# Modulation products and router logits in four column strips of TensorE, with the upper two strips copied by ScalarE and added by VectorE

## The chip, the cores and the metric

The kernel runs on one core of a Trainium2 chip. The metric is device time in microseconds from the start to the end of one execution; lower is better. Five engines work from queues of their own and meet at semaphores: TensorE (PE; its weight loads are shown as PEld), VectorE (DVE), ScalarE (ACT), GpSimd (POOL) and SyncE (SP), which issues most of the transfers from HBM.

## The reference, cut to what matters

Two layers of a hybrid diffusion trunk on 512 latent tokens and 256 context tokens of width 1024, all in float32. Layer 0 has attention, layer 1 gated linear attention; each is followed by a routed mixture of 16 experts. Every sub-layer begins with a norm whose result is scaled and shifted by vectors made from a condition, one for the latent and one for the context:

```python
m  = jnp.split((silu(c)     @ ada_w[layer] + ada_b[layer])[:, None, :], 6, axis=-1)
mc = jnp.split((silu(c_ctx) @ ada_w[layer] + ada_b[layer])[:, None, :], 6, axis=-1)
u  = rms_norm(h, norm1_g[layer]) * (1 + m[1]) + m[0]      # and so on for m[2] to m[5]
...
aff = softmax((u @ w_router), axis=-1)                    # 16 experts
gate, idx = lax.top_k(aff.transpose(0, 2, 1), cap)
```

The products with `ada_w` (1024 x 6144 per layer) are the modulation products, and `u @ w_router` gives the router logits. These two are what the change touches.

## The kernel before, in words

The program is written out by hand, engine by engine, in 15 phases with a meeting of the engines between them: the first norm, the input projection, the attention, the output projection, the norm and routing of layer 0, its experts, then the same for layer 1 with the linear attention.

**Modulation chunks.** The 6144 columns of one layer are 12 chunks of 512. The two conditions are two columns of a stationary tile `SC` of 128 x 32 (the other 30 are zero), and a chunk is a sum over 8 blocks of 128 rows: 8 matrix products of 512 columns, two TensorE instructions each. The even blocks go to partitions 0 to 31 of bank 7 and the odd ones to partitions 32 to 63, two column strips of the array, so that the result comes as two partial sums, in rows 0 and 1 and in rows 32 and 33. ScalarE copies these 34 rows to `ADA_ROWS` (line 1721). Two chunks make one vector of 1024; TensorE then turns it (line 622, eight transposes) and VectorE adds the partial sums and the bias (lines 1186 and 1188), and makes the scale for a norm (line 1192). TensorE starts a chunk only when the rows of the chunk before are in `ADA_ROWS` (`ada_s.rows`), and a vector's first chunk only when the columns of the vector before are done (`ada_s.cols`). Each chunk's weights are 2 MB in a slot of the ring, which its last product frees for the next load.

**Where the chunks run.** `ada_at` says at which place each chunk and each turn is done, and each engine calls `ada(place)` there. Four chunks come ahead of the first norm; eight follow every second unit of the input projection (a unit is 128 tokens by 512 columns, line 874, followed by the turning of the heads of the unit before, line 862); four are cut into four pieces of two products each (line 965), one piece per step of the attention loop, which goes over 16 wide pairs of heads, 8 context pairs and 24 pairs of the second head group; two are in the routing of layer 0, four behind the experts of layer 0, and two in the routing of layer 1.

**Router logits.** In the norm ahead of a routing the logits of each tile of 128 tokens are 8 products (line 639) in the same two strips, `RWP` of 128 x 32 against 128 columns. ScalarE copies 48 rows (line 1762), and a product with a selection matrix over these 48 rows adds the two halves and turns them (line 648).

**Routing.** VectorE finds the 64 largest of each expert's row in 8 rounds of three operations (lines 1269 to 1271). Behind the seventh round (`r == CAP_L // 8 - 2`) it does the column sums of the modulation vector whose chunks TensorE and ScalarE have worked on meanwhile. In layer 0 TensorE makes the gate rows (line 675) ahead of the chunks, and ScalarE copies them (line 1997) ahead of the chunks' rows; in layer 1 the chunks come first, and the gate rows wait for the column sums.

Of the kernel before, what the change touches and what calls it, by code (L numbers as in the profile page):

```python
# [34 lines left out]
P = 128  # L35
# [11 lines left out]
E = 16  # L47
# [7 lines left out]
SLOT = 4096  # L55
ADA_W, ADA_R = 32, 34


# [39 lines left out]
def build(nc, A, out, stop=None):  # L98
    ctx = ExitStack()
    with ctx:  # L100
# [162 lines left out]

        ada_s = group("ada", "product", "rows", "turned", "cols")
        norm_s = dict(zip(((0, 0), (0, 1), (1, 0), (1, 1)), uses(
# [72 lines left out]
        for what, l, i in ada_steps(1, range(2)):  # L338
            for piece in range(4 if what == "chunk" else 1):
                at = ada_rest.pop(0)  # L340
                ada_pieces.append((at, what, l, i, piece))
            ada_at[(3, at)] = [(what, l, i)]
# [257 lines left out]
        def _(pe):  # L600
            mm = nc.tensor.matmul

            def ada(where):

                for what, l, i in ada_at.get(where, ()):
                    if what == "chunk":
# [6 lines left out]
                        for k in range(KD):  # L613
                            half = (k % 2) * ADA_W
                            last = mm(bank(7)[half:half + ADA_W, :], SC[:, k, :], slot(("ada", l, i))[:, k, :],  # L615
                                      start=(k < 2), stop=(k >= KD - 2))
                        last.then_inc(ada_s.product, 1)
# [8 lines left out]
            def norm_turn(l, w, tiles):  # L626
# [4 lines left out]
                def logits(t):  # L631
                    pe.wait_ge(s.evac_act, s.n.evac_act + t + 1)
                    pe.wait_ge(s.evac_dve, s.n.evac_dve + t + 1)
                    r = rt[l]
                    if t >= 2:
                        pe.wait_ge(r.part_out, r.n.part_out + t - 1)
                    for k in range(KD):
                        half = (k % 2) * ADA_W
                        last = mm(bank(5 + t % 2)[half:half + ADA_W, 0:P], RWP[:, k, :], UT[:, k, t * P:(t + 1) * P],
                                  start=(k < 2), stop=(k >= KD - 2))  # L640
                    last.then_inc(r.part, 1)

                def regroup(t):
# [3 lines left out]
                    pe.wait_ge(r.part_out, r.n.part_out + t + 1)  # L647
                    last = mm(bank(4)[:, t * E:(t + 1) * E], LROW[0:48, t % 2, :], CONST[0:48, C_SEL:C_SEL + E],
                              start=True, stop=True)
# [299 lines left out]
            def ada_piece(i):  # L949

                for at, what, l, c, piece in ada_pieces:
# [6 lines left out]
                    if piece == 0:  # L958
                        wait_full(pe, ("ada", l, c))
                        pe.wait_ge(ada_s.rows, g)  # L960
                        if g % 2 == 0:
                            pe.wait_ge(ada_s.cols, g // 2)
                    for k in (2 * piece, 2 * piece + 1):
                        half = (k % 2) * ADA_W
                        last = mm(bank(7)[half:half + ADA_W, :], SC[:, k, :], slot(("ada", l, c))[:, k, :],
                                  start=(k < 2), stop=(k >= KD - 2))
                    if piece == 3:
                        last.then_inc(ada_s.product, 1)
                        pe.drain().then_inc(free(("ada", l, c)), 1)
# [207 lines left out]
        def _(dve):  # L1177
            v = nc.vector

            def ada(where):  # L1180

                for what, l, i in ada_at.get(where, ()):
                    if what == "turn":
                        dve.wait_ge(ada_s.turned, 6 * l + i + 1)
# [57 lines left out]
            def route(l, tiles):  # L1242
# [24 lines left out]
                for r in range(CAP_L // 8):  # L1267
# [3 lines left out]
                    dve_after(v.match_replace(affT[0:48], g8, affT[0:48], -2.0))  # L1271
                    if r == CAP_L // 8 - 2:
                        ada(("route", l, 2))

# [436 lines left out]
        def _(act):  # L1711
            a = nc.scalar.activation

            def ada(where):

                for what, l, i in ada_at.get(where, ()):
                    if what == "chunk":
                        act.wait_ge(ada_s.product, 12 * l + i + 1)
                        if i % 2 == 0 and (l, i) != (0, 0):
                            act.wait_ge(ada_s.turned, 6 * l + i // 2)  # L1720
                        a(ADA_ROWS[:, (i % 2) * BW:(i % 2 + 1) * BW], bank(7)[0:ADA_R, :], ACT.Copy).then_inc(ada_s.rows, 1)

# [35 lines left out]
            def evac_part(l, t):  # L1758

                r = rt[l]  # L1760
                act.wait_ge(r.part, r.n.part + t + 1)
                a(LROW[0:48, t % 2, :], bank(5 + t % 2)[0:48, 0:P], ACT.Copy).then_inc(r.part_out, 1)

# [551 lines left out]
```

## Time and profile before

| what | value |
|---|---|
| median of 3 runs | 2260.93 us (2256.16 to 2261.87) |
| the profiled execution | 2263.17 us, its span from first to last instruction 2261.1 us |
| TensorE busy (matrix products) | 1946.2 us, 86% of the span |
| VectorE busy | 1085.2 us, 48% |
| ScalarE busy | 903.1 us, 40% |
| DMA | 527 MB, mean 233 GB/s over the span |
| modulation products (lines 615 and 965) | 20 chunks whole, 4 in pieces |

Busy shares are means over stages that have different limits, so each stage is read by itself. Times in the rows are microseconds from the start of the span, and the duration follows the start; `x16` is the number of instructions merged in the row; "idle before" with its releaser says how long the engine stood still and what ended that.

### The profile page before, as it was taken

Reading aid. Unit: us, or ns where it says so; the run is one execution under the profiler, and the core shown is the slowest. Engines: PE = TensorE matmul, PEld = TensorE weight load, DVE = VectorE, ACT = ScalarE, POOL = GpSimd, SP = SyncE. Lnnn points to the kernel's source line nnn. Section 1 sums busy time; section 2 is a strip of 40 time slices with the busy share of each in tenths; the row PEclk is TensorE's granted clock in tenths of the full one; section 3 lists DMA queues with packets and bytes.
Section 4 is the critical chain, followed back from the end, with each engine's and each line's share of the span. In section 5 each row is a group of like instructions: output and inputs, shape, how many; then the busy total and the mean of one; then the engine's idle time right before and its main releaser. Section 6 shows DMA issues by size and latency. Waiting matters only on the chain. (4 is left out here: it accounts for less than half of the span.)

```text
span 2261.1 us, 25265 instructions
## 1 busy us (share of the span) xinstructions
PE 1946.2 (86%) x8984; PEld 1107.6 (49%) x8984; DVE 1085.2 (48%) x1745; ACT 903.1 (40%) x1488; POOL 230.0 (10%) x240
## 2 busy tenths in 40 slices
PE   3999989889869999999999599878895977787776
PEld 1444466564446676766766276655443322222221
DVE  1542246671369999999998323427615101100110
ACT  2221236561247888888886424623202100000000
POOL 2000010000000222222221000010001001000100
PEclk9999999999979999999999699998997999999998
DMA  9333301303358999999996520110208999999996
GB/s 313 84 112 112 132 36 38 113 10 140 130 219 334 361 385 376 371 382 368 387 370 227 200 75 30 45 38 1 89 24 344 383 404 403 408 410 405 404 412 254
DMA packets 80038, 527.32 MB, mean 233 GB/s; under 512 B 7042, under 2 KB 8097, under 8 KB 55393
## 3 DMA queue, kind: packets, MB, share of 16 engines
q1 hardware_dynamic: 67504, 488.65, 55.3%
q0 software_dynamic: 10960, 36.86, 6.0%
q10 hardware_dynamic: 1504, 0.87, 0.1%
q8 instruction: 45, 0.74, 0.1%
q14 instruction: 25, 0.20, 0.0%
HBM read 505.39 MB, written 20.99 MB: 233 GB/s over the span
## 5 line engine op out<-in xcount | busy, mean ns | idle before, releaser
L1338 DVE TENSOR_TENSOR WSPLIT<-RING,WSPLIT 128x1024 fp32r<-128x1024 f32 x384 | 448.4, 1218 | 37.4 <-ACT WSPLIT L1797 36.0
L1797 ACT ACTIVATE WSPLIT<-RING 128x1024 fp32r<-128x1024 f32 x384 | 399.3, 1061 | 97.2 <-PE PS L737 88.2
L737 PE MATMUL PS<-WSPLIT,XSPLIT 128*96 128x512 f32 x1536 | 368.2, 397 | 7.6 <-issue 4.4
L787 PE MATMUL PS<-RING,XR 128*64 128x512 f32 x1024 | 252.8, 647 | 78.5 <-DMA RING<-in_moe_w_up 38.3
L737 PEld LDWEIGHTS PS<-WSPLIT,XSPLIT 128*96 128x96 f32 x1536 | 246.5, 163 | 116.7 <-DVE WSPLIT L1338 9.7
L787 PEld LDWEIGHTS PS<-RING,XR 128*64 128x64 f32 x1024 | 74.4, 147 | 245.8 <-issue 131.3
L874 PE MATMUL PS<-RING,UT 128*128 128x512 f32 (+1 forms) x480 | 191.2, 552 | 3.7 <-issue 1.9
L737 PE MATMUL PS<-WSPLIT,HSPLIT 128*96 128x512 f32 x768 | 185.2, 397 | 4.3 <-DVE WSPLIT L1338 4.3
L1391 DVE TENSOR_TENSOR XR<-XR,PS 128x512 f32<-128x512 f32 x16 | 11.0, 687 | 318.0 <-PE PS L787 318.0
L737 PEld LDWEIGHTS PS<-WSPLIT,HSPLIT 128*96 128x96 f32 x768 | 123.5, 162 | 63.2 <-DVE WSPLIT L1338 7.0
L790 PE MATMUL PS<-RING,XR 128*64 128x512 f32 x512 | 121.3, 618 | 24.4 <-DMA RING<-in_moe_w_down 24.3
L874 PEld LDWEIGHTS PS<-RING,UT 128*128 128x128 f32 x480 | 89.2, 190 | 95.5 <-issue 90.6
L1025 PE MATMUL PS<-WPART,UHIGH 128*128 128x512 f32 x320 | 105.8, 412 | 6.9 <-ACT RING L2060 5.0
L615 PE MATMUL PS<-RING,SC 128*32 128x512 f32 x320 | 81.1, 653 | 35.0 <-DMA VCOL<-in_norm_g 26.1
L2205 POOL DMA_INDIRECT residual<-XR,IDXS x16 | 73.4, 4590 | 282.1 <-DVE XR L1326 282.1
L1831 ACT ACTIVATE XR<-PS,MCOL,ACOL 128x64 f32<-128x64 f32 x68 | 21.9, 402 | 177.5 <-PE PS L804 177.5
L1384 DVE SCALAR_TENSOR_TENSOR XR<-PS,GCUR,MROW 64x512 f32<-64x512 f32 x32 | 24.0, 749 | 128.6 <-PE PS L790 128.3
L1590 DVE TENSOR_TENSOR WPART<-RING,WPART 128x512 fp32r<-128x512 f32 x48 | 32.8, 691 | 107.7 <-ACT WPART L2072 107.4
L790 PEld LDWEIGHTS PS<-RING,XR 128*64 128x64 f32 x512 | 35.3, 140 | 98.0 <-issue 60.9
L692 PE MATMUL PS<-RING,UT 128*128 128x512 f32 x192 | 82.6, 592 | 0.0
L1436 DVE TENSOR_REDUCE STAT<-XR 128x8 f32<-128x512 f32 x24 | 16.5, 686 | 132.6 <-ACT XR L1909 132.6
L1498 DVE TENSOR_REDUCE STAT<-PS 128x1 f32<-128x768 f32 (+2 forms) x96 | 63.2, 686 | 34.9 <-PE PS L905 33.8
(258 smaller groups left out, 2434.7 us busy)
## 6 DMA issues: line engine op xcount, KB each, us to landing
RING<-in_moe_w_gate SPq DMA_DIRECT2D x64, 2048.0 KB, 12.9
RING<-in_moe_w_up SPq DMA_DIRECT2D x64, 2048.0 KB, 13.6
RING<-in_moe_w_down SPq DMA_DIRECT2D x64, 2048.0 KB, 11.1
RING<-in_ada_w SPq DMA_DIRECT2D x24, 2048.0 KB, 13.4
RING<-in_gla_w_in SPq DMA_DIRECT2D x6, 2048.0 KB, 8.1
RING<-in_attn_w_in SPq DMA_DIRECT2D x4, 2048.0 KB, 8.1
xhat<-XR POOLq DMA_DIRECT2D x10, 512.0 KB, 16.4
RING<-in_gla_w_out SPq DMA_DIRECT2D x2, 2048.0 KB, 10.6
```

Source lines behind the costliest of these rows:

```text
L615: last = mm(bank(7)[half:half + ADA_W, :], SC[:, k, :], slot(("ada", l, i))[:, k, :], start=(k < 2), stop=(k >= KD - 2))
L692: last = mm(bank(2 * (t % 2) + n), MIXT[:, k, t * P:(t + 1) * P], wv[:, k % 4, n * BW:(n + 1) * BW], start=(k == 0), stop=(k == KD - 1))
L737: last = mm(bank(out + nn)[0:NPAD, :], X[:, x_part, kk, :], w[:, w_part, nn * BW:(nn + 1) * BW], start=(kk == 0 and x_part + w_part == 0), ...
L787: last = mm(o.rearrange("p (x k) -> p x k", k=4), X, w.rearrange("p (x k) -> p x k", k=KD)[:, :, 4 * nn:4 * nn + 4], start=(kk == 0), stop ...
L790: last = mm(o, X, w[:, nn * BW:(nn + 1) * BW], start=(kk == 0), stop=(kk == KD - 1))
L874: last = mm(bank(u % 4)[:, 0:w], UT[:, k, t * P:(t + 1) * P], slot(("win", c))[:, k, 0:w], start=(k == 0), stop=(k == KD - 1))
L1025: last = mm(out, at, by, start=(k == 0 and n == 0), stop=(k == KD - 1 and n == 2))
L1338: v.tensor_tensor(w[:, 1], RING[:, sl, k * D:(k + 1) * D], w[:, 0].bitcast(F32), ALU.subtract).then_inc(slot_free[sl] if k == 3 else s.low, 1)
L1498: v.tensor_reduce(SM[:, at:at + 1], sc, X_AXIS, ALU.max, negate=True).then_inc(att.negmax, 1)
L1590: v.tensor_tensor(WPART[:, g_ % 4, 1, :], slot(("gla", c))[:, k, :], WPART[:, g_ % 4, 0, :].bitcast(F32), ALU.subtract).then_inc(ft.wlo, 1)
L1797: a(WSPLIT[:, buffer_of(e, i), 0], RING[:, sl, k * D:(k + 1) * D], ACT.Copy).then_inc(s.high, 1)
L2205: pool.indirect_dma_start(ACC[l], bass.IndirectOffsetOnAxis(IDXS[0:n, 0:1], 0), Y[0:n, :], None, compute_op=ALU.add).then_inc(s.scattered, 16)
```

## The change

All modulation products and router logits use four column strips instead of two: block k goes to partitions 32 * (k % 4). The result comes as four partial sums. For the modulation, ScalarE copies the upper two strips (rows 64 to 97 of the bank) to `ADA_ROWS`, and VectorE adds the lower two (rows 0 to 33) onto them; only this add now signals `rows`. The turning and the column sums stay as they are. In the attention a chunk has two pieces of four products instead of four pieces of two, so that the later chunks and turns move to earlier steps. In the routing VectorE visits the two chunks behind the third and the fifth round, and the column sums stay behind the seventh. The logits' copy and regrouping go over 112 rows.

```diff
-        ada_s = group("ada", "product", "rows", "turned", "cols")
+        ada_s = group("ada", "product", "upper", "rows", "turned", "cols")
...
-            for piece in range(4 if what == "chunk" else 1):
+            for piece in range(2 if what == "chunk" else 1):
...
-                            half = (k % 2) * ADA_W
-                            last = mm(bank(7)[half:half + ADA_W, :], SC[:, k, :], slot(("ada", l, i))[:, k, :],
-                                      start=(k < 2), stop=(k >= KD - 2))
+                            strip = (k % 4) * ADA_W
+                            last = mm(bank(7)[strip:strip + ADA_W, :], SC[:, k, :], slot(("ada", l, i))[:, k, :],
+                                      start=(k < 4), stop=(k >= KD - 4))
...
-                        half = (k % 2) * ADA_W
-                        last = mm(bank(5 + t % 2)[half:half + ADA_W, 0:P], RWP[:, k, :], UT[:, k, t * P:(t + 1) * P],
-                                  start=(k < 2), stop=(k >= KD - 2))
+                        strip = (k % 4) * ADA_W
+                        last = mm(bank(5 + t % 2)[strip:strip + ADA_W, 0:P], RWP[:, k, :], UT[:, k, t * P:(t + 1) * P],
+                                  start=(k < 4), stop=(k >= KD - 4))
...
-                    last = mm(bank(4)[:, t * E:(t + 1) * E], LROW[0:48, t % 2, :], CONST[0:48, C_SEL:C_SEL + E],
+                    last = mm(bank(4)[:, t * E:(t + 1) * E], LROW[0:112, t % 2, :], CONST[0:112, C_SEL:C_SEL + E],
...
-                    for k in (2 * piece, 2 * piece + 1):
+                    for k in range(4 * piece, 4 * piece + 4):
...
+                    if what == "chunk":
+                        half = ADA_ROWS[:, (i % 2) * BW:(i % 2 + 1) * BW]
+                        dve.wait_ge(ada_s.upper, 12 * l + i + 1)
+                        v.tensor_tensor(half, bank(7)[0:ADA_R, :], half, ALU.add).then_inc(ada_s.rows, 1)
...
-                    if r == CAP_L // 8 - 2:
-                        ada(("route", l, 2))
+                    if r in (2, 4, 6):
+                        ada(("route", l, r // 2 - 1))
...
-                        a(ADA_ROWS[:, (i % 2) * BW:(i % 2 + 1) * BW], bank(7)[0:ADA_R, :], ACT.Copy).then_inc(ada_s.rows, 1)
+                        a(ADA_ROWS[:, (i % 2) * BW:(i % 2 + 1) * BW], bank(7)[ADA_HIGH:ADA_HIGH + ADA_R, :], ACT.Copy).then_inc(ada_s.upper, 1)
...
-                a(LROW[0:48, t % 2, :], bank(5 + t % 2)[0:48, 0:P], ACT.Copy).then_inc(r.part_out, 1)
+                a(LROW[0:112, t % 2, :], bank(5 + t % 2)[0:112, 0:P], ACT.Copy).then_inc(r.part_out, 1)
```

## Rows read from the trace of the kernel before

**Rows 1.** Stretches: length, busy PE, PEld, DVE, ACT, POOL, clock, DMA share, GB/s.
```profile
46.00:50.00 4.00, 3.34 (x8) 0.85 (x10) 0.45 (x3) 0.00 (x0) 0.00 (x0) 0.50 1.05 400
...
69.80:307.00 237.20, 233.65 (x726) 110.55 (x726) 72.74 (x191) 42.95 (x118) 4.21 (x8) 1.00 0.32 107
...
397.00:432.00 35.00, 31.77 (x256) 17.78 (x256) 19.07 (x57) 17.51 (x59) 0.00 (x0) 1.00 0.50 127
```

**Rows 2.** Groups by line and shape, input projection: busy us, mean ns, idle before.
```profile
L874 PE MATMUL PS<-RING,UT 128*128 128x512 f32 x384 | 169.6, 595 | 3.7 <-issue 1.9 <-ACTq L223 1.7
...
L1443 DVE TENSOR_TENSOR XR<-PS,STAT 128x512 f32<-128x512 f32 x24 | 16.6, 692 | 6.6 <-ACT STAT L1921 6.6
```

**Rows 3.** Timeline of one chunk in the input projection.
```profile
84.26 0.14 PEld L615 LDWEIGHTS PS<-RING,SC 128*32 128x32 f32 x4 [0.17 <-issue]
84.26 3.63 PE L615 MATMUL PS<-RING,SC 128*32 128x512 f32 x16
...
84.72 0.12 PEld L615 LDWEIGHTS PS<-RING,SC 128*32 128x32 f32 x2 [0.31 <-issue]
...
87.94 0.59 ACT L1721 ACTIVATE MROW<-PS 34x512 f32<-34x512 f32 x1 [1.60 <-PE PS L615]
```

**Rows 4.** Timeline ahead of the first norm.
```profile
26.11 6.30 PE L615 MATMUL PS<-RING,SC 128*32 128x512 f32 x16 [26.11 <-DMA VCOL<-in_norm_g]
...
32.94 1.04 ACT L1869 ACTIVATE XR<-H 128x1024 f32<-128x1024 f32 x1
...
33.18 3.63 PE L615 MATMUL PS<-RING,SC 128*32 128x512 f32 x16 [0.77 <-ACT MROW L1721]
...
42.04 4.07 DVE L1411 TENSOR_SCALAR XR<-H,STAT 128x1024 f32<-128x1024 f32 x6 [1.09 <-ACT STAT L1735]
...
42.54 1.09 PE L622 MATMUL PS<-CONST,MROW 34*128 34x34 f32 x8 [5.73 <-ACT MROW L1721]
...
46.66 6.27 PE L615 MATMUL PS<-RING,SC 128*32 128x512 f32 x16 [3.03 <-DVE MCOL L1188]
...
59.52 0.17 DVE L1192 SCALAR_TENSOR_TENSOR ACOL<-MCOL,VCOL 128x16 f32<-128x16 f32 x1
```

**Rows 5.** Timeline in the norm of layer 0's routing: logits of one tile.
```profile
620.80 1.07 PE L639 MATMUL PS<-UT,XR 128*32 128x128 f32 x16
```

**Rows 6.** Timeline in the wide pairs of the attention: TensorE, then ScalarE's copy.
```profile
335.51 1.13 PE L907 MATMUL PS<-RING 64*128 64x512 f32 x4
...
341.50 1.13 PE L907 MATMUL PS<-RING 64*128 64x512 f32 x4
...
346.50 1.13 PE L907 MATMUL PS<-RING 64*128 64x512 f32 x4
...
352.68 1.13 PE L907 MATMUL PS<-RING 64*128 64x512 f32 x4
...
354.17 1.09 PE L931 MATMUL PS<-CONST,XR 128*128 128x128 f32 x8
...
352.61 0.59 ACT L1721 ACTIVATE MROW<-PS 34x512 f32<-34x512 f32 x1 [0.71 <-PE PS L965]
```

**Rows 7.** Timeline of the routing of layer 0.
```profile
633.72 4.08 ACT L1997 ACTIVATE MROW<-PS 64x1024 f32<-64x1024 f32 x2 [8.28 <-PE PS L675]
...
636.10 0.69 DVE L1269 MAX8 XR<-XR 48x8 f32<-48x512 f32 x1
...
637.97 0.59 ACT L1721 ACTIVATE MROW<-PS 34x512 f32<-34x512 f32 x1 [0.17 <-ACT MROW L1997]
...
645.27 0.17 DVE L1186 TENSOR_TENSOR MCOL<-PS,VCOL 128x16 f32<-128x16 f32 x1
```

**Rows 8.** Chain that ended last, routing of layer 1: start, duration, what.
```profile
1722.34 0.70 DVE XR L1269
...
1731.93 5.20 PE PS L675 x32
```

**Rows 9.** Timeline behind the experts of layer 0.
```profile
1263.49 0.59 ACT L1721 ACTIVATE MROW<-PS 34x512 f32<-34x512 f32 x1
```

More of the change, by code:

```diff
@@ L56 @@
 ADA_W, ADA_R = 32, 34
+ADA_HIGH = 2 * ADA_W
 C_ID, C_ROPE, C_MASKF, C_MASKB, C_RESET = 0, 128, 128 + LT * 128, 256 + LT * 128, 384 + LT * 128
@@ L962, in ada_piece @@
                             pe.wait_ge(ada_s.cols, g // 2)
-                    for k in (2 * piece, 2 * piece + 1):
[L964 to L967, printed above, removed]
+                    for k in range(4 * piece, 4 * piece + 4):
+                        strip = (k % 4) * ADA_W
+                        last = mm(bank(7)[strip:strip + ADA_W, :], SC[:, k, :], slot(("ada", l, c))[:, k, :],
+                                  start=(k < 4), stop=(k >= KD - 4))
+                    if piece == 1:
                         last.then_inc(ada_s.product, 1)
```

## The prediction

> **What bounds the kernel now.** I read the stage table first (busy time of each engine by stretch), then for each stage that holds a touched instruction the timeline and the list of groups, last the chain of waits. The change touches 24 chunks of the modulation product (4 ahead of the first norm, 8 in the input projection, 4 in the attention, 2 in each routing, 4 behind the experts of layer 0) and the router logits of two norms. What a shorter chunk or a longer hand-over is worth differs by stage.
>
> In the input projection TensorE is the bound: busy 233.7 of 237.2 us, VectorE 72.7 [rows 1]. Its 512-column products take 169.6 us for 384 instructions, 0.44 us each [rows 2]. A chunk has 16 instructions of the same 512 columns and takes 3.63 us [rows 3], 0.22 us plus a tail of about 0.2: its two strips stream at the same time, in 8 rounds of 0.43 us. The weight loads of a round come as a pair of 0.12 us behind 0.31 us of idleness, once per 0.43 us [rows 3]: they lie under the round before. ScalarE's copy of a chunk takes 0.59 us.
>
> Ahead of the first norm the engines wait in turn for one another [rows 4]; in the routings VectorE's rounds of maxima are on the path, by the chain of waits.
>
> **The change part by part. A chunk.** Four strips make 4 rounds of 0.43 us, 1.72 instead of 3.44: 1.72 us less at the 2.4 GHz level, twice that at 1.2 GHz, where a chunk takes 6.3 us [rows 4]. No row shows four strips. Bounds: nothing saved, or all of 1.72. Instructions would start every 0.107 us; the logits already start 16 in 1.07 us, 0.067 each [rows 5], and the four loads at a chunk's start take 0.14 us [rows 3], a third of a round. I take 1.72. VectorE's new add of 34x512 reads PSUM and SBUF; the nearest row, with the same operands, takes 0.69 us for 128x512 [rows 2], with the hand-over 0.73.
>
> The Trainium skill, "TensorE: Matmul & The Clock Gate", Part 3 (Packing small matmuls), speaks against it twice. It says that weight loads run under matmuls in flight only where the row groups differ; these strips share all their rows, yet the loads of two strips are hidden here [rows 3], so the trace disagrees at two strips. It also gives 3.07x measured for four row tiles, not 4x; by that figure a chunk, 6.87 us in one strip, would be an estimated 2.24 us plus its tail.
>
> **Input projection.** 8 chunks x 1.72 = 13.8 us less. What is added lies beside TensorE: the next use of the rows is two units (about 15 us) later, and VectorE has 164 us idle. SP loads the next chunk as soon as one is freed, so it keeps the same two units for it. -13.8, and 0 if nothing is saved per chunk.
>
> **Ahead of the first norm.** Now [rows 4]: chunk 0 26.11 to 32.4 at the slow pace, ScalarE's six squares from 32.94, chunk 1 at 33.18 under them, VectorE's six scalings 42.04 to 46.1, chunk 2 at 46.66 slow again (granted clock 0.50 [rows 1]), the last VectorE work ends at 59.7. New: chunk 0 ends 2.8 us earlier, at 29.6, since the squares wait only for its copy (the inputs have landed before it starts, by the DMA view); so the scalings end at 43.3. But VectorE adds chunk 0 only behind its scalings, and TensorE may start chunk 1 only after that add: chunk 1 leaves its cover. From 43.3: add 0.7, chunk 1 at the slow pace 3.6 (47.6), copy and add 1.4 (49.0), turn 1.1 [rows 4] and two column sums 0.4 (50.5), chunk 2 3.5 (54.0), copy and add 1.4 (55.4), chunk 3 between 1.9 and 3.5 (57.3 to 58.9), copy, add, turn and the last VectorE work 3.1: 60.4 to 62.0, against 59.7. SP's load into the slot of chunk 1 (the second projection weight) waits some 5 us longer, and is wanted only six units into the projection. All fast from chunk 2 on would give 58.8. I take +1.5; ends -0.9 and +2.3.
>
> **Attention.** A piece is now 4 products in four strips, two rounds as before, and a chunk has 2 pieces, not 4. Steps with wide pairs (up to 15) had 8 pieces and 2 copies; they get 7 pieces, one turn, 3 copies. One pair takes 5.00 us (341.50 to 346.50), 5.99 with a piece (335.51 to 341.50), 6.18 with a piece and its copy (346.50 to 352.68) [rows 6]. Piece against turn is even, one more copy 0.2. The add is worse: the copy ends at 353.2, so VectorE is free at 353.9, with the reciprocal and scaling of that pair still to do, and TensorE wants them at 354.17 [rows 6]; without the add it waits for neither. I take 0.75 per add (ends 0 and copy plus add, 1.28): 3 x 0.75. In the narrow context pairs 7 pieces and a turn go, 7 x 0.99 + 1.09 = 8.0 us, where TensorE is busy 31.8 of 35.0 us, VectorE 19.1, ScalarE 17.5 [rows 1]. Without them the pairs would hang more on the hand-overs between engines; I take 6.5 (4.0 to 8.0), less 0.3 for the fourth add. Together -6.5 + 0.3 + 0.2 + 2.3 = -3.7 (ends -7.8 and +0.7).
>
> **Norms with logits.** Ten tiles. TensorE runs gapless there, 1.07 us of a tile being the logits [rows 5]. Four strips could halve the 0.86 us of streaming, but 16 instructions in 0.43 us would start every 0.027 us, well below any spacing the rows show; and VectorE's own work of a tile is close behind. Between 0 and 10 x 0.43; I take -1.3. Longer copy and regrouping (112 rows for 48) cost nothing: the 34-row copy (0.59) and the 128-row sum (0.69) show time by columns.
>
> **Routing, layer 0.** VectorE's fourth round of maxima starts at 636.10; ahead of it there is now the add of the first chunk. ScalarE copies it only behind two gate copies of 4.08 us from 633.72, from 637.97 to 638.56 [rows 7]; a faster chunk does not help. VectorE stands 2.5 us, adds 0.7, and adds the second chunk two rounds later without a wait: 0.7. +4.0. Behind VectorE wait the gather and with it all experts of layer 0, which have no other start. It can't be less than the two adds, 1.4.
>
> **Routing, layer 1.** The chain runs through these rounds (1722.34) to the gate rows at 1731.93 [rows 8]. ScalarE has no gate copies first, so its copy is ready before the fourth round. Two adds: +1.4. Slots 3 and 4 refill some 2 us later; the DMA queue still has another slot in hand by then.
>
> **Behind the experts of layer 0.** ScalarE copies the last chunk at 1263.49, behind squares that wait for the returned stream [rows 9], and squares again behind it. Shorter chunks and longer hand-overs both lie under that: 0. Without this cover the four chunks would win 4 x 1.0.
>
> **Sum.** 1.5 - 13.8 - 3.7 - 1.3 + 4.0 + 1.4 = -11.9. From the profiled execution, 2263.2 us (span 2261.1), that is 2251.3; the median of the runs, 2260.9, is 2.3 lower. I say 2250.
>
> **Rivals.** *Strips overlap only in part.* If each round of four stood still for one pair of loads (0.12 us [rows 3]), a chunk would stream 4 x 0.55 = 2.20. In the projection 8 x 0.48 = 3.8 comes back, ahead of the norm (slow pace mostly) 3.4, in the attention 8 pieces x 0.24 = 1.9: sum -2.8, 2260. For it: no row has four strips; against: two overlap fully. The Trainium skill's 3.07x, from the same page, would give the same size.
>
> *Slower: no more than two strips overlap.* Then chunks keep 3.63 us. Projection 0; ahead of the norm chunk 1 alone costs 6.3 us outside its cover and four hand-overs 3: +9; attention, 8 pieces of 1.84 against 16 of 0.99 and the adds: +2.5; routing +4.0 and, with a slow chunk behind the first add, +2.7; logits 0. Sum +18, 2281. Between -11.9 at 1.72 and +18 at 3.44 the sign turns at about 2.4 us of streaming, a speed-up of 2.9 over one strip alone. The hidden loads of two strips [rows 3] speak against it. The Trainium skill's rule on row groups, from that page, would lead here too.
>
> *The change does not do what it says in the projection*: VectorE, waiting in its order for each copy, holds up the units, and TensorE's gain turns into a wait. Sum without the 13.8: +1.9, 2265. Against: VectorE idles for 69% of that stage [rows 1].
>
> **How the numbers follow.** Forecast 0.76, partial overlap 0.09, only two strips 0.09, no gain in the projection 0.06. About 0.3% (6.8 us) is what a measurement here can tell from no change. The forecast's own ends: -0.9 - 13.8 - 7.8 - 4.3 + 5.4 = -21 and 2.3 - 13.8 + 0.7 + 5.4 = -5.4, 2242 to 2258; it counts 0.69 faster, 0.06 same, 0.01 slower. Partial overlap: 0.03, 0.05, 0.01; two strips: slower; the last: 0.04 same, 0.02 slower. Faster 0.72, same 0.15, slower 0.13. The range 2243 to 2261 takes in partial overlap.
>
> **What would show it.** Chunks of about 1.9 us fast and 3.5 slow with four loads per 0.43 us; the projection about 223 us long; in layer 0's routing a wait of VectorE of about 2.5 us behind ScalarE's copy; context pairs without pieces below 2.5 us. Chunks above 2.6 us, waits of TensorE in the projection, or more than one add per chunk on the attention's path would make it wrong.

## The result and the profile after

The changed kernel takes 2246.96 us, the median of 5 runs (2243.03 to 2247.85); the kernel before takes 2260.21 us beside it (5 runs, 2256.16 to 2261.87). The ratio is 0.9942, with an interval of 0.9928 to 0.9957: 13 us faster, where 10.9 were forecast. The profiled execution has a span of 2244.5 us (2261.1 before), so the two profiles differ by 16.6 us.

Cut at the same events, the two traces give this ledger. A stage runs from its first event to that of the next; "rest" is all other stages together. Their code is the same in both kernels, except for the four chunks behind the experts of layer 0, and their sum moves from profile to profile, between 1646.5 and 1656.0 us over the kernels of this study.

| stage | before | after | difference | forecast |
|---|---|---|---|---|
| start, to the first unit of the projection | 69.85 | 71.68 | +1.8 | +1.5 |
| input projection | 237.27 | 223.87 | -13.4 | -13.8 |
| attention, to the gate rows of the output projection | 207.44 | 203.81 | -3.6 | -3.7 |
| norm, layer 0 (first turn to first maxima) | 21.57 | 19.17 | -2.4 | -1.3 in both norms |
| norm, layer 1 | 15.06 | 14.16 | -0.9 | |
| routing, layer 0 (first maxima to first turn of the experts) | 25.84 | 29.19 | +3.3 | +4.0 |
| routing, layer 1 | 30.40 | 31.57 | +1.2 | +1.4 |
| rest | 1653.67 | 1651.05 | -2.6 | 0 |

The touched stages add up to -14.0 us, where the forecast's sum was -11.9; 2.0 us of the difference are the logits'.

First the stretch of the input projection, which answers to the second row of [rows 1], with the same columns:

```profile
71.60:295.50 223.90, 220.01 (x726) 107.12 (x726) 78.20 (x199) 43.04 (x118) 4.20 (x8) 1.00 0.34 113
```

In the projection TensorE is busy 220.0 of 223.9 us, 13.6 us less than in [rows 1]; VectorE has 5.5 us more work, the 8 adds, and is still idle for 65% of the stage. TensorE stays the bound, and what it saves, the stage saves. Now one chunk there, which answers to [rows 3]:

```profile
86.08 0.16 PEld L616 LDWEIGHTS PS<-RING,SC 128*32 128x32 f32 x8 [0.17 <-issue]
86.08 1.92 PE L616 MATMUL PS<-RING,SC 128*32 128x512 f32 x16
...
86.54 0.13 PEld L616 LDWEIGHTS PS<-RING,SC 128*32 128x32 f32 x4 [0.30 <-issue]
...
86.97 0.13 PEld L616 LDWEIGHTS PS<-RING,SC 128*32 128x32 f32 x4 [0.30 <-issue]
```

Its 16 instructions take 1.92 us in place of 3.63. The loads come as four in 0.13 us, once per 0.43 us: four rounds, whose loads lie under the round before, as the pairs did in [rows 3].

Ahead of the first norm, answering to [rows 4]:

```profile
25.74 3.64 PE L616 MATMUL PS<-RING,SC 128*32 128x512 f32 x16 [25.74 <-DMA VCOL<-in_norm_g]
...
39.03 4.07 DVE L1416 TENSOR_SCALAR XR<-H,STAT 128x1024 f32<-128x1024 f32 x6 [1.09 <-ACT STAT L1740]
43.13 0.68 DVE L1187 TENSOR_TENSOR MROW<-PS,MROW 34x512 f32<-34x512 f32 x1
...
43.96 3.44 PE L616 MATMUL PS<-RING,SC 128*32 128x512 f32 x16 [14.58 <-DVE MROW L1187]
...
50.45 3.60 PE L616 MATMUL PS<-RING,SC 128*32 128x512 f32 x16 [0.56 <-DVE MCOL L1193]
...
55.57 1.92 PE L616 MATMUL PS<-RING,SC 128*32 128x512 f32 x16 [1.52 <-DVE MROW L1187]
...
60.44 0.17 DVE L1197 SCALAR_TENSOR_TENSOR ACOL<-MCOL,VCOL 128x16 f32<-128x16 f32 x1
```

The first chunk ends 3 us earlier. Then the second one, which started at 33.18 before, stands 14.58 us for VectorE's add, which waits behind the six scalings. It now lies on the chain with its whole length, and VectorE's last work ends 0.9 us later than the 59.7 of the kernel before. Another 0.9 us is lost behind it, where TensorE begins to turn the tiles of the norm:

```profile
59.95 2.05 PE L659 MATMUL PS<-CONST,XR 128*128 128x128 f32 x16 [0.87 <-DVEq L223]
```
```profile
60.86 3.54 PE L660 MATMUL PS<-CONST,XR 128*128 128x128 f32 x16 [0.88 <-DVEq L224]
```

The first 16 of these transposes ran at a granted clock of 1.00 before (first line) and run at 0.54 now (second line). It is not the shorter chunks alone that lower the clock here: with two strips and the same hand-over, in the first experiment below, they take 3.57 us.

In the attention one wide pair, where the add falls between VectorE's operations; the last line is a turn of the probabilities, which before waited for no scaling:

```profile
319.04 0.59 ACT L1726 ACTIVATE MROW<-PS 34x512 f32<-34x512 f32 x1 [0.74 <-PE PS L966]
...
319.66 0.68 DVE L1187 TENSOR_TENSOR MROW<-PS,MROW 34x512 f32<-34x512 f32 x1 [2.13 <-ACT MROW L1726]
...
320.45 0.62 DVE L1514 TENSOR_SCALAR XR<-XR,STAT 128x768 f32<-128x768 f32 x1
...
321.13 1.09 PE L932 MATMUL PS<-CONST,XR 128*128 128x128 f32 x8 [0.46 <-DVE XR L1514]
```

The pair with the add takes 5.53 us, against 5.00 in [rows 6].

Last the two routings. In layer 0, answering to [rows 7]: VectorE's fourth round of maxima (621.20) waits for an add which waits 2.13 us for ScalarE, and ScalarE was busy with the gate copies.

```profile
615.64 4.08 ACT L2002 ACTIVATE MROW<-PS 64x1024 f32<-64x1024 f32 x2 [7.81 <-PE PS L676]
...
619.89 0.59 ACT L1726 ACTIVATE MROW<-PS 34x512 f32<-34x512 f32 x1 [0.17 <-ACT MROW L2002]
620.59 0.68 DVE L1187 TENSOR_TENSOR MROW<-PS,MROW 34x512 f32<-34x512 f32 x1 [2.13 <-ACT MROW L1726]
621.20 0.68 DVE L1274 MAX8 XR<-XR 48x8 f32<-48x512 f32 x1
```

In layer 1, the chain that ended last, answering to [rows 8] (start, duration, what):

```profile
1717.03 6.69 PE PS L676 x32
1723.74 1.09 ACT MROW L2006
1724.85 1.09 ACT MROW L2006
...
1726.07 0.04 POOLq L221
...
1726.20 0.19 POOL IDXG L2213
...
1726.91 3.85 DMA XR<-xhat,IDXG
```

The gate rows take 6.69 us, 5.20 in [rows 8], and the gather follows the gate copies and the meeting of the engines behind them (line 221), not the indices.

### The profile page after: what moved, and what is told of

Same layout as the page of the kernel before. It is cut to its first block and busy times, and to the rows that moved or that the text cites. A ratio compares the mean times of both kernels' runs of the same rounds, so it can differ in the third digit from the quotient of the medians.

```text
span 2244.5 us, 25293 instructions
## 1 busy us (share of the span) xinstructions
PE 1897.4 (85%) x8984; PEld 1091.7 (49%) x8984; DVE 1100.5 (49%) x1769; ACT 904.6 (40%) x1488; POOL 233.7 (10%) x240
## 5 line engine op out<-in xcount | busy, mean ns | idle before, releaser
L788 PE MATMUL PS<-RING,XR 128*64 128x512 f32 x1024 | 245.7, 630 | 87.5 <-DMA RING<-in_moe_w_up 43.3
L791 PE MATMUL PS<-RING,XR 128*64 128x512 f32 x512 | 118.4, 605 | 23.6 <-DMA RING<-in_moe_w_down 23.6
L2210 POOL DMA_INDIRECT residual<-XR,IDXS x16 | 73.4, 4590 | 279.6 <-DVE XR L1331 279.6
L616 PE MATMUL PS<-RING,SC 128*32 128x512 f32 x320 | 52.0, 780 | 55.0 <-DVE MROW L1187 26.5
L1026 PEld LDWEIGHTS PS<-WPART,UHIGH 128*128 128x128 f32 x320 | 58.9, 192 | 31.7 <-issue 13.6
## 6 DMA issues: line engine op xcount, KB each, us to landing
RING<-in_moe_w_up SPq DMA_DIRECT2D x64, 2048.0 KB, 13.7
RING<-in_moe_w_down SPq DMA_DIRECT2D x64, 2048.0 KB, 11.2
```

Source lines behind the costliest of these rows:

```text
L616: last = mm(bank(7)[strip:strip + ADA_W, :], SC[:, k, :], slot(("ada", l, i))[:, k, :], start=(k < 4), stop=(k >= KD - 4))
L788: last = mm(o.rearrange("p (x k) -> p x k", k=4), X, w.rearrange("p (x k) -> p x k", k=KD)[:, :, 4 * nn:4 * nn + 4], start=(kk == 0), stop ...
L791: last = mm(o, X, w[:, nn * BW:(nn + 1) * BW], start=(kk == 0), stop=(kk == KD - 1))
L1026: last = mm(out, at, by, start=(k == 0 and n == 0), stop=(k == KD - 1 and n == 2))
L2210: pool.indirect_dma_start(ACC[l], bass.IndirectOffsetOnAxis(IDXS[0:n, 0:1], 0), Y[0:n, :], None, compute_op=ALU.add).then_inc(s.scattered, 16)
```

## The experiments

Each is an edit of the changed kernel. Stages are those of the ledger; a ratio without another name is against the kernel before.

**Two strips with everything else kept.**

```diff
-strip = (k % 4) * ADA_W          # in chunks, pieces and logits
+strip = (k % 2) * ADA_W
...
-v.tensor_tensor(half, bank(7)[0:ADA_R, :], half, ALU.add)
+v.tensor_tensor(half, bank(7)[0:ADA_R, :], half, ALU.max)
...
# ScalarE copies rows 0 to 33 in a chunk and 48 rows in a tile of logits
```

> Two strips everywhere (chunks and logits), with the new hand-over, the new pieces and the new places kept; ScalarE copies the lower strips, and VectorE, in place of the add, takes the maximum of that copy and the same bank rows, which leaves the value as it was at the same cost. It tells what the four strips themselves are worth. Theory A (the streaming of four strips is where the gain comes from): the chunk goes back to 3.63 us, the input projection to 237 us (223.9 with four strips), the logits of a tile to 1.07 us, and the time to about 2281 us, the sum of the forecast's rival with two strips (+18 on the kernel before), 34 above the changed kernel; the layer-0 routing about 2.7 us longer than with four. Theory B (the gain comes from the pieces and their new places, or from the order of the visits): the time stays within 7 us of the changed kernel's 2247 us and the projection near 224 us.

Measured: 2278.47 us, ratio 1.0094 (1.0065 to 1.0124), 19 us slower than the kernel before by the medians and 21 by the ratio. The projection is 237.26 us, the attention 212.17, the norms 21.30 and 15.12, the start 77.14. Theory A holds, and the rival's 2281 was near. Three of its terms were off, though: against the kernel before, the start rose by 7.3 us, not 9, and the attention by 4.7, not 2.5; and layer 0's routing, where a slow second chunk was to cost 2.7 us more, is 29.29 us with two strips and 29.19 with four. The second chunk there takes the same time in both:

```profile
650.95 3.63 PE L616 MATMUL PS<-RING,SC 128*32 128x512 f32 x16 [2.25 <-DVE MROW L1187]
```
```profile
621.42 3.64 PE L616 MATMUL PS<-RING,SC 128*32 128x512 f32 x16 [3.96 <-DVE MROW L1187]
```

Two strips (first line) stream it at the 2.4 GHz level, a granted clock of 1.00, after a pause of TensorE of 2.25 us; four strips (second line) at 1.2 GHz, 0.50, after a pause of 3.96 us. So the clock took back what the strips gave.

**The projection alone as before.**

```diff
+n = 2 if where[0] == 2 else 4
-strip = (k % 4) * ADA_W
+strip = (k % n) * ADA_W
...
+if where[0] == 2:   # ScalarE copies rows 0 to 33 and signals rows; no add
```

> Only the 8 chunks of the input projection go back to two strips, copied straight by ScalarE, with no add; all other chunks and the logits stay as changed. Theory A (TensorE is the bound there, so 8 x 1.72 us of streaming is what the projection gives): the projection goes from 223.9 to about 237.5 us, and the time rises by 13.5 us to about 2260 us, so that the other places together are worth about nothing. Theory B (VectorE's added work or waits cost something in the projection which the streaming hides): the projection comes back to less than 237.3 us, by up to 8 x 0.69 = 5.5 us, and the time to 2255 to 2260 us.

Measured: projection 237.26 us, 2259.34 us in all, ratio 0.9998 (0.9984 to 1.0011). Theory A. The last two kernels together price the hand-over there: two strips with eight adds and two strips without any give the same 237.26 us, so the adds cost nothing in this stage. And with the projection's share taken away nothing is left: all other gains and losses of the change cancel within 0.2%.

**Logits alone in two strips.**

```diff
-strip = (k % 4) * ADA_W
+strip = (k % 2) * ADA_W
...
# ScalarE's copy and the regrouping go over 48 rows, not 112
```

> Only the router logits go back to two strips and 48 rows. Theory A (the logits' four strips are what shortened the two norms, and the forecast of 1.3 us was too small because instructions can start closer together than it thought): the logits of a tile go back from 0.65 to 1.07 us, the two norm stages lengthen by 2.4 and 0.9 us, 3.3 together, 2250 us in all. Theory B (the norms became shorter for another reason, such as the run-to-run difference of a profile): they change by less than 1 us together, and the time stays at 2247 us. By the forecast's own term it would be 1.3 us.

Measured: norms 21.54 and 15.19 us, 2.37 and 1.03 more. Theory A. One tile's logits in the changed kernel, then in this one:

```profile
605.25 0.65 PE L640 MATMUL PS<-UT,XR 128*32 128x128 f32 x16 [0.63 <-ACT UT L1751]
```
```profile
599.82 1.07 PE L640 MATMUL PS<-UT,XR 128*32 128x128 f32 x16
```

The difference of 0.42 us is nearly the whole 0.43 that halved streaming could give: 16 instructions of 128 columns in four strips do start closely enough. Ten tiles give 4.2 us at most; the stages gave 3.4, or 3.8 against the other kernels with four strips here, whose second norm takes 13.7 us and not 14.16. The total (2251.99 us, ratio 0.9970, 0.9954 to 0.9986) overlaps the changed kernel's interval.

**The first add ahead of the statistics.**

```diff
+            ada((0, 0))
             statistics(0, 0, TT)
...
-            for i in range(6):
+            for i in range(1, 6):
                 ada((0, i))
```

> VectorE adds the first chunk ahead of the first norm's statistics and six scalings, not behind them, so that TensorE can start chunk 1 while ScalarE squares. Theory A (the start lost 1.8 us because chunk 1, with its 3.4 us, left its cover): chunk 1 starts near 31 us and not at 43.96, chunk 2 follows the scalings, and the first unit of the projection starts about 4 to 5 us earlier than 71.7 us; the time falls to about 2242 us. Theory B (what follows is set by something else, such as the weights of the projection or the clock at its low level): the first unit starts less than 1.5 us earlier, and the time stays within 2 us of 2247.

Measured: start 66.55 us, 5.1 less than with the change and 3.3 less than before it; 2240.68 us, ratio 0.9921 (0.9895 to 0.9948). Theory A: chunk 1 is back under the squares. In the total the interval overlaps the changed kernel's, but the stage repeats: the last two kernels below have the same order and start the projection at 66.5 and 68.2 us, and no kernel with the add behind the scalings before 71.7.

```profile
30.50 0.68 DVE L1187 TENSOR_TENSOR MROW<-PS,MROW 34x512 f32<-34x512 f32 x1 [23.66 <-ACT MROW L1727]
31.68 3.46 PE L616 MATMUL PS<-RING,SC 128*32 128x512 f32 x16 [1.93 <-DMA RING<-in_ada_w]
39.41 4.07 DVE L1417 TENSOR_SCALAR XR<-H,STAT 128x1024 f32<-128x1024 f32 x6 [1.17 <-ACT STAT L1741]
```

**Layer 0's gate copies behind the first chunk.**

```diff
+                ada(("route", l, 0))
                 if l == 0:
                     gate_rows(s, l, 5, 0)
-                for i in range(3):
+                for i in range(1, 3):
# ScalarE: first chunk's copy, gate copies, second chunk's copy
```

> Layer 0's routing alone: TensorE does the first chunk ahead of the gate rows, and ScalarE copies that chunk ahead of its two gate copies; the second chunk stays behind them. Theory A (the 3.3 us that the routing lost are two adds of 0.69 us and a wait of VectorE of 2.13 us behind ScalarE's gate copies): VectorE finds the copy ready at the fourth round and stands for nothing; the stage from the first maxima to the experts goes from 29.2 us to about 27.1, the two adds alone over the 25.8 us of the kernel before. Theory B (the experts wait for something else, such as the gate copies or the gather): the stage stays within 0.7 us of 29.2 us. The total time moves by 2 us at most, about 2245 us.

Measured: the stage is 26.83 us (29.19 with the change), 1.0 above the kernel before. Theory A: the add before the fourth round waits for nothing.

```profile
615.13 0.59 ACT L1727 ACTIVATE MROW<-PS 34x512 f32<-34x512 f32 x1 [6.20 <-PE PS L616]
...
619.59 0.68 DVE L1188 TENSOR_TENSOR MROW<-PS,MROW 34x512 f32<-34x512 f32 x1
620.20 0.68 DVE L1275 MAX8 XR<-XR 48x8 f32<-48x512 f32 x1
```

In the total (2245.43 us, 0.9947, 0.9932 to 0.9961) 2.4 us can't be told from the changed kernel.

**Layer 1's indices turned ahead of the gate rows.**

```diff
-                if l == 1:
-                    pe.wait_ge(ada_s.cols, 12)
-                    gate_rows(s, l, 5, 0)
                 pe.wait_ge(s.packed, s.n.packed + 1)
                 ...
                 last.then_inc(s.routed, 1)
+                if l == 1:
+                    pe.wait_ge(ada_s.cols, 12)
+                    gate_rows(s, l, 5, 0)
```

> Layer 1's routing alone: TensorE turns the packed indices ahead of the gate rows, and not behind them. In the changed kernel the indices are packed at 1719.8 us and turned only at 1723.6, behind gate rows that take 6.67 us (5.18 before the change) with a granted clock of 0.50. Theory A (the gate rows are on the path, and their slower pace is where 1.5 us of the routing went): the stage from the first maxima to the experts goes from 31.6 to about 27.8 us, since the gate rows then lie under the gather of the rows, and the time to about 2243 us. Theory B (the gather or the weights of the experts set the end of the stage): it stays within 1 us of 31.6.

Measured: the stage is longer, 33.22 us; 2247.68 us in all (0.9958, 0.9939 to 0.9977). Neither theory's range holds, and theory A was wrong about the way the gate rows hold the stage:

```profile
1720.51 5.24 PE L676 MATMUL PS<-CONST,MCOL 128*128 128x128 f32 x32
...
1720.96 0.18 DVE L1294 COPY GATET<-PS 128x16 f32<-128x16 f32 x1
1725.79 2.19 ACT L2006 ACTIVATE MROW<-PS 64x512 f32<-64x512 f32 x2 [14.13 <-PE PS L676]
1728.24 0.18 POOL L2213 COPY IDXG<-IDXT 64x1 int32<-64x1 int32 x1 [35.53 <-ACTq L224]
```

The indices are ready at 1721.1, and GpSimd copies the first of them at 1728.24, 0.26 us behind the end of the gate copies: it waits for ScalarE's end of the phase. The gate rows start 3.15 us later against the first maxima than in the changed kernel, and the copies behind them end 1.7 us later.

**Spare products that keep TensorE busy in that routing.**

```diff
                 for i in range(3):
                     ada(("route", l, i))
+                    for j in range(4 if l and i != 1 else 0):
+                        mm(bank(6)[0:ADA_W, :], SC[:, j, :], UT[:, j, 0:BW], start=True, stop=True)
```

> Layer 1's routing alone: four spare products into an unused bank behind the first chunk, and four behind the turn, so that TensorE does not stand still for 4.9 and 3.8 us there. It tells why the gate rows became slower. Theory A (the faster chunks leave TensorE idle, so the granted clock is at its low level when the gate rows start, and they run 32 x 0.208 us): with the spare work the granted clock of the gate rows is higher, and they take 5.2 us or less, down to about 4.3. Theory B (the gate rows are slower for another reason, the reads of the columns that were just written, say): they stay at 6.7 us.

Measured (one run, 2251.87 us): the gate rows take 3.84 us, not 6.67. What makes them slow is the granted clock, as theory A says. The stretch of the gate rows in the changed kernel, then here; the sixth number behind the length, those in brackets not counted, is the granted clock:

```profile
1717.00:1723.60 6.60, 6.57 (x32) 6.48 (x32) 2.62 (x8) 0.00 (x0) 0.00 (x0) 0.54 1.00 428
```
```profile
1718.30:1722.20 3.90, 3.90 (x34) 3.70 (x34) 1.46 (x6) 0.00 (x0) 0.00 (x0) 1.00 1.00 426
```

Here TensorE had been busy for 6.0 of the 7.3 us ahead of the gate rows, there for 1.1 of 6.0 us. In the changed kernel the clock stood at the 1.2 GHz level by then (0.50 from 1711 to 1717 us). That the faster chunks alone did this is not shown: with two strips and the same visits of VectorE, in the first experiment, the gate rows take 6.40 us, 5.18 before the change. The stage did not become shorter (32.18 us): the gather was issued 1.6 us earlier against the first maxima, but its rows were used 6.2 us later, not 4.0.

**No add: the strips added by a product.**

```diff
-last = nc.tensor.transpose(bank(7)[:, ADA_R * k:ADA_R * (k + 1)], ADA_ROWS[:, k::KD], ident[0:ADA_R, 0:ADA_R])
+last = mm(bank(7)[:, 2 * k:2 * k + 2], ADA_ROWS[:, k::KD], CONST[0:112, C_SEL:C_SEL + 2], start=True, stop=True)
-a(..., bank(7)[ADA_HIGH:ADA_HIGH + ADA_R, :], ACT.Copy).then_inc(ada_s.upper, 1)
+a(..., bank(7)[0:112, :], ACT.Copy).then_inc(ada_s.rows, 1)      # VectorE's add is gone
```

> No add of VectorE at all: ScalarE copies 112 rows of the bank in one copy, and the turn becomes a product with the selection matrix, which adds the four strips and leaves 16 columns; VectorE adds the bias only. Four strips stay. It takes away the hand-over that the change added. Theory A (the hand-over to VectorE costs 4 x 0.7 at the start, 3 x 0.53 in the attention, 3.3 and 1.4 us in the two routings, and nothing in the projection; a longer copy costs nothing, since copies go by columns): the start goes from 71.7 to below 70 us, the attention from 203.8 to about 202.2, the routings from 29.2 to 26 and from 31.6 to 30.2; the turns may take up to 1.07 us longer each where they are on the path (four in the projection, 4 us at most); the time falls by 4 to 9 us, to 2238 to 2243. Theory B (the product with the selection matrix takes twice a turn or more and eats it): the projection lengthens by over 4 us and the time stays at 2247 or above.

Measured: 2267.46 us, ratio 1.0038 (1.0023 to 1.0053). Theory A's gains are there, start 66.22 and layer 0's routing 26.45 us, and copies of 112 rows take 0.60 us where 34 rows take 0.59; theory B's price is far larger than it said: projection 243.03, attention 212.65.

```profile
114.85 3.86 PE L623 MATMUL PS<-CONST,MROW 112*128 112x2 f32 x16
...
118.56 8.81 PE L875 MATMUL PS<-RING,UT 128*128 128x512 f32 x16
```
```profile
114.80:118.60 3.80, 3.80 (x19) 3.80 (x17) 3.02 (x7) 0.69 (x2) 0.00 (x0) 1.00 0.75 243
118.60:122.00 3.40, 3.40 (x7) 1.50 (x8) 0.17 (x1) 0.00 (x0) 0.00 (x0) 0.67 1.04 395
```

A turn takes 3.86 us, 1.07 before, for 16 instructions that each load 112 x 128 weights and move two columns. And the unit behind it takes 8.81 us where the changed kernel has 7.13: behind 3.9 us of such products the granted clock is 0.67 in the next stretch. Four turns cost 4 x 2.79 = 11.2 us and the four units behind them 1.68 + 2.58 + 1.68 + 2.77 = 8.7, each against the same unit of the changed kernel; the stage lost 19.2.

**Layer 1's column sums two rounds earlier.**

```diff
-                    if r in (2, 4, 6):
-                        ada(("route", l, r // 2 - 1))
+                    at = ((2, 4, 6), (1, 3, 4))[l]
+                    if r in at:
+                        ada(("route", l, at.index(r)))
```

> Layer 1's routing alone: VectorE visits the two chunks behind the second and the fourth round and makes the column sums behind the fifth, not behind the third, fifth and seventh. Turning the indices ahead of the gate rows had made this stage longer (33.2 us for 31.6), since the gather there followed ScalarE's gate copies, 0.3 us after their end. Theory A (what opens the gather is the meeting of the engines behind the gate copies, so the chain is column sums, gate rows, gate copies, meeting): the column sums come 4.4 us earlier, the gate rows start at about 12.7 us after the first maxima and not at 17.7, the first index copy of GpSimd comes some 4.5 us earlier, and the stage goes from 31.6 to 27 to 28 us; the time to about 2243 us. Theory B (the gather ends when the data lands, whatever opens it): the stage stays at 31 to 32 us.

Measured: stage 31.60 us, 2246.7 us in all (0.9951, 0.9933 to 0.9969). The chain moved as theory A said: GpSimd's first index copy comes 21.6 us after the first maxima, not 26.9; what it waits for last is now VectorE's own end of the phase (1721.86), 0.4 us behind the gate copies. The end did not move, as theory B said. The chain:

```profile
1722.03 0.19 POOL IDXG L2214
...
1722.74 9.17 DMA XR<-xhat,IDXG
```

The gather takes 9.17 us, 3.85 in the changed kernel. Stretches of this kernel, DMA share next to last:

```profile
1722.70:1728.70 6.00, 0.00 (x0) 0.00 (x0) 0.00 (x0) 0.00 (x0) 0.98 (x1) 0.63 1.01 401
1728.70:1732.00 3.30, 0.00 (x0) 0.00 (x0) 0.00 (x0) 0.00 (x0) 0.00 (x0) 0.50 0.55 179
```

All 16 DMA engines are full with the experts' weights for six of the nine us.

**Three edits together.** The first add ahead of the statistics, the four chunks of the routings back in two strips without an add, and layer 1's column sums behind the fifth round.

```diff
+            ada((0, 0))
             statistics(0, 0, TT)
+n = 2 if where[0] == "route" else 4      # strips; ScalarE copies rows 0 to 33, no add
-                    if r in (2, 4, 6):
-                        ada(("route", l, r // 2 - 1))
+                    if r == (6, 4)[l]:
+                        ada(("route", l, 2))
```

> Three edits together on the changed kernel: VectorE adds the first chunk ahead of the first norm's statistics; the four chunks of the two routings go back to two strips, copied straight by ScalarE, with no add; in layer 1's routing the column sums come behind the fifth round, not the seventh. Four strips stay at the start, in the projection, in the attention, behind the experts of layer 0 and for the logits. If the stages add up: start 66.6 us (71.7), projection 223.9, attention 203.7, layer 0's routing 25.8 (29.2), layer 1's 26 to 28 (31.6): 5.1 + 3.4 + 4.5 = 13 us less than the changed kernel, 2234 us, 25 less than the kernel before. If the routing does not move, since the gather's end is set by something else, 2240 us.

Measured: 2235.79 us, ratio 0.9903 (0.9886 to 0.9921), faster than both kernels. Start 66.47, projection 223.90, attention 203.63, layer 0's routing 25.74: as expected. Layer 1's routing is 32.24, with a gather issued at 1713.16 and landed at 1722.6: the second of the two outcomes named, and the total lies between 2234 and 2240. The chain shows why earlier column sums buy nothing more here:

```profile
1682.87 28.83 DMA xhat<-XR
...
1712.44 0.19 POOL IDXG L2218
...
1713.16 9.30 DMA XR<-xhat,IDXG
```

ScalarE's gate copies end at 1708.32, but GpSimd waits for the last of the normalized rows (`xhat`), which the gather reads, to land in HBM. That write took 28.83 us, with all DMA engines full (a share of 1.02 from 1682.9 to 1711.7).

**The last weight block behind the gather**, on top of these three.

```diff
-4: lambda: after_phase(13)
+4: lambda: [after_phase(13), sp.wait_ge(tl.gathered, 16)]
```

> The kernel with the three edits, and one more: the last weight block that SyncE asks for ahead of layer 1's experts (half of the first expert's third matrix, 2 MB, wanted only some 17 us into the expert) is asked for behind the landing of the first gather. In the two kernels with early column sums the gather was issued 4 to 5 us earlier against the first maxima, and its rows landed no earlier: the DMA engines were full with weights until about 3 us before the landing. Theory A (the gather lands when the weights asked for ahead of it are through): with 2 MB less in front, about 5 us at 420 GB/s, the gather lands 4 to 5 us earlier and the stage goes from 32.2 to 27 to 28.5 us; the time falls by up to 4.5 us to about 2231 us, or by less if the experts' weights, which are streamed all through layer 1's experts, take it back. Theory B (the gather has a latency of its own, 3 to 9 us): the stage stays at 32 us, the time at 2236 us or above.

Measured: the stage is 26.64 us. Theory A: with 2 MB less in front the gather, issued at 1714.79, is used at 1718.85.

```profile
1714.79 0.98 POOL L2219 DMA_INDIRECT XR<-xhat,IDXG  x1 [0.54 <-POOL IDXG L2218]
...
1718.85 1.11 PE L806 MATMUL PS<-CONST,XR 64*128 64x64 f32 x8 [7.03 <-DMA XR<-xhat,IDXG]
```

The time is 2234.11 us, ratio 0.9887 (0.9864 to 0.9910), which can't be told from the three edits alone. The experts of layer 1 took 513.75 us, 509.81 there: in these two profiles 3.9 of the 5.6 us come back. The DMA share is 0.99 through those experts, so their stream of weights may set the end. But that stage varies from 507.5 to 518.1 us over all kernels of this study, and whether the gain stays is open.

## Why the prediction was right, and which steps missed

**A chunk and the projection** went as forecast: 1.92 us, four hidden loads per round, -13.4 us for -13.8. The Trainium skill, "TensorE: Matmul & The Clock Gate", Part 3 (Packing small matmuls), says in one sentence that weight loads overlap matmuls in flight only where the row groups differ, and in another that loads into the background weight buffer are pulled ahead as well. The first alone does not fit the trace: these four strips share all their rows, and the loads are hidden. That the background buffer is the way is not shown here. The 3.07x for four row tiles in the same part of the Trainium skill is also below what four column strips gave here, where 16 instructions of 0.43 us, 6.9 in all, end in 1.92, 3.6 times as fast.

**The rival with two strips** was the right counterweight: it came out 19 to 21 us slower, where 18 were said. Its own sum leaves out the two adds in layer 1's routing, 1.4 us by the forecast's price (0.9 measured). **The gain lost in the projection** was not seen, as VectorE's idle time there made likely.

**The start** lost 1.8 us for the forecast's 1.5, in part by luck. The way it described cost 0.9 us in this profile; the other 0.9 us came from the first turns of the norm at the lower clock, which the forecast put at nothing. Six kernels of this study have the change's code ahead of the projection; they start it at 71.8 to 73.4 us. In all seven VectorE's last work ends between 60.6 and 62.3 (the forecast said 60.4 to 62.0), by how much of the last two chunks runs at 1.2 GHz, and the first 16 turns take 3.4 to 3.7 us. The mean of the seven starts, the changed kernel's own among them, is 72.5 us, 2.7 above the one profile of the kernel before and beyond the forecast's end of +2.3.

**The attention** met -3.7 with -3.6, but by two misses that cancel. From the second wide pair to the last the steps lengthened by 1.65 us, from 77.83 to 79.48, where 0.2 + 2.25 were said: an add costs 0.53 us, not 0.75 (without the add, in the kernel that adds by a product, the same pairs take 5.00 us again). The remaining pairs gave 5.3, not 6.2: context pairs without a piece take 2.14 or 2.7 to 3.0 us in turn, 2.5 on average, and not all below 2.5. The upper end of the forecast's term, +0.7, does not come out of its parts: -4.0 + 0.3 + 0.2 + 3 x 1.28 is +0.3.

**The logits** were the term that missed most: 3.3 us for 1.3. The bound was right (0 to 4.3), the value in it wrong. It leaned on the closest spacing that the rows happened to show, 0.067 us, which was no limit but the pace of two strips.

**Layer 0's routing** lost 3.3 for 4.0: VectorE's wait was 2.13 us, not 2.5, and behind an add the next maxima start 0.61 us later, not 0.7. Copying the gates behind the first chunk removed the wait.

**Layer 1's routing** came out at +1.2 for +1.4, by a mechanism that was only half seen, and the number by luck. The two adds delayed the column sums by 1.2 us, as said. But the gate rows became 1.5 us slower, since the granted clock was low when they began, and that was not foreseen; then the gather became 1.55 us shorter (3.85 us for 5.40), since the weights ahead of it were through by then. These two cancel. The forecast's remark on the DMA queue looked only at whether refills come late. What it missed is that the refills decide when the gather lands, so that 5.3 us less on VectorE's chain moved nothing until a weight block was moved too. The Trainium skill, "DMA: Bandwidth & Descriptors", section Issuing engines are not separate DMA queues, says that transfers started by the sync and gpsimd engines run on the same 16 DMA engines and interleave; the trace agrees, 9.17 us for a gather amid weights and 3.85 without most of them.

**Behind the experts of layer 0** nothing moved that can be told: the last chunk's copy still lies between squares that wait for the returned stream.

## What to carry to other kernels

A faster operation pays where its engine is the bound: the projection gave all of the net gain, and the rest of the change cancelled out. When a change adds a second engine to a hand-over, look in each place at what that engine does just ahead: an add in the wrong place took a chunk out of its cover (5.1 us) or stood behind gate copies (2.4 us), and its place, not its 0.68 us, was the price. Before shortening a chain that ends in a transfer, see whether the DMA engines are free when it is issued, and which other transfers it waits for. And price the products that follow a longer hand-over at either level of the clock: the first turns of the norm and layer 1's gate rows took 1.5 us more each at the lower one.

## What the runs showed of the hardware that was not expected

- The logits' 16 instructions of 128 columns take 0.65 us in four column strips, 0.041 each; in two strips 1.07.
- A turn written as a product with a two-column matrix (16 instructions, 112 x 128 weights each) takes 3.86 us, where eight transposes of 34 x 128 take 1.07; the granted clock then fell from 1.00 to 0.67 over the next 3.4 us.
- Gate rows of 32 instructions took 3.84 us at a granted clock of 1.00 and 6.67 at 0.54, by what TensorE did in the us before; the first 16 turns of the norm took 2.05 us at 1.00 and 3.54 at 0.54.
- A gather issued while the DMA engines were full with weights took 9.17 us, and 3.85 us where their share was 0.35 over its time (1727.0 to 1730.9 us in the changed kernel). A write of 512 KB among such weights took 28.83 us to land, in the kernel with three edits.
